# The output product in seven half products for each pair of token tiles

## The diff under test

Tiles go in 17 pairs. Two tiles' left halves and right halves (512 columns each) form a 2x2 block matrix, and `w_out` another. The first two pairs are multiplied as before, while GpSimd folds the weights: differences and sums of their quarters, which are split into high and low parts as well. The other 15 pairs take seven half products in place of eight (a half product: 4 blocks of rows, 512 columns, 12 matmuls). For that GpSimd makes four sums of the turned quarters, `S1` to `S4`; VectorE and GpSimd add up the products (`part_2`, `part_3`, ...) before the gate and the input are applied. Turned quarters are copied out of PSUM by ScalarE before they are split. The root mean square of mixer D is now summed inside ScalarE's squares and applied by ScalarE, and its gain is folded into the last quarter of the weights' rows. The two tiles of the next pair are turned behind the first and the second product, and their rows are mixed a pair ahead. Stores go out on SyncE's queue.

The diff, cut to its core:

```diff
+OUT_PIECES = [(h, m) for pair in range(2) for h in range(2) for m in (pair, pair + 2)]
...
+def output_pairs(eng):
+
+    pairs = N_TOK // P // 2
+    with eng.Fori(2, pairs - 4) as n:
+        yield n
+    for p in range(pairs - 4, pairs):
+        yield p
...
+            for p in output_pairs(sp):
+                t = p * 2
+                ahead(sp, t * (P * DM * 4), (t + 1) * (P * DM * 4), *((t + b) * (P * n) for b in (4, 5, 6, 7) for n in (4, 4 * W_GRP, 8 * W_GRP, 4 * P1_W)))
+                if more(t + 4):
+                    sp.wait_ge(turned, t * 2 + 6)
+                    load_tail(t + 4, 0)
+                for s in range(2):
+                    sp.wait_ge(sent[s], p * 16)
+                    load_x(t + s, s)
+                if more(t + 5):
+                    sp.wait_ge(turned, t * 2 + 8)
+                    load_tail(t + 5, 1)
+                for n in (6, 7):
+                    if more(t + n):
+                        sp.wait_ge(on_done, t + n - 1)
+                        sp.wait_ge(conv_done, t + n - 1)
+                        load_mix(t + n, n % 2)
+                store(t, 0, p)
+                store(t + 1, 1, p)
...
+            def norm(t, s):
+                pool.wait_ge(sq_done, t + 1)
+                pool.tensor_tensor(ve[s], ss[s], eps, ALU.add).then_inc(ve_done, 1)
+                pool.wait_ge(ve_done, t + 1)
+                pool.tensor_tensor(r[s], ve[s], half_pow, ALU.pow).then_inc(r_done, 1)
 
             def join(t, s):
+                begun_a, begun_d = (g_ad[:, n, :] if isinstance(t, int) and t == 0 else mix[s][:, 3 * n, :] for n in range(2))
+                pool.wait_ge(tail_in[s], (t - s) * (TAIL_LOADS * 8) + TAIL_LOADS * 16)
+                pool.tensor_tensor(mix[s][:, 0, :], ya[s], begun_a, ALU.mult)
+                pool.tensor_tensor(mix[s][:, 2, :], mix[s][:, 2, :], yc[s], ALU.mult)
+                pool.wait_ge(conv_done, t + 1)
+                pool.tensor_tensor(mix[s][:, 1, :], conv[s], mix[s][:, 1, :], ALU.mult)
+                pool.wait_ge(on_done, t + 1)
+                pool.tensor_tensor(mix[s][:, 3, :], normed_rows(t, s), begun_d, ALU.mult).then_inc(mixed, 1)
...
+            def fold(m, which):
+                out, a, b = ((r11[m], r12[m], r11[m]), (r_t3[m], r22[m], r12[m]), (r22[m], r22[m], r11[m]), (r21[m], r21[m], r22[m]))[which]
...
+                    pool.wait_ge(t_sum, 4 * m + 3)
+                pool.tensor_tensor(out, a, b, ALU.subtract).then_inc(t_sum, 1)
+
+            def sum_first(q):
+                pool.wait_ge(copied, q * 4 + 3)
+                pool.tensor_tensor(slot(S3), slot(A11), slot(A21), ALU.subtract).then_inc(s_sum, 1)
+                pool.wait_ge(copied, q * 4 + 4)
+                pool.tensor_tensor(slot(A21), slot(A21), slot(A22), ALU.add).then_inc(s_sum, 1)
+
+            def sum_second(q):
+                pool.wait_ge(s_sum, q * 4 + 2)
+                pool.wait_ge(lo_done, split_at(q, "first"))
+                pool.tensor_tensor(slot(A11), slot(A21), slot(A11), ALU.subtract).then_inc(s_sum, 1)
+
+            def sum_last(q):
+                pool.wait_ge(s_sum, q * 4 + 3)
+                pool.wait_ge(lo_done, split_at(q, "a12"))
+                pool.tensor_tensor(slot(A12), slot(A12), slot(A11), ALU.subtract).then_inc(s_sum, 1)
...
+            for p in output_pairs(pool):
+                a, b = p * 2 + 4, p * 2 + 5
+                if more(a):
+                    norm(a, 0)
+                if not prompt(p):
+                    sum_first(p + 1)
+                if more(b):
+                    norm(b, 1)
+                if not prompt(p):
+                    sum_second(p + 1)
+                if more(a):
+                    join(a, 0)
+                if not prompt(p):
+                    sum_last(p + 1)
+                pool.wait_ge(u3_done, p + 1)
+                pool.wait_ge(p5_kept, p + 1)
+                pool.tensor_tensor(part_2, part_2, part_b, ALU.add).then_inc(u4_done, 1)
+                pool.tensor_tensor(part_b, part_3, part_b, ALU.add).then_inc(c22_done, 1)
+                if more(b):
+                    join(b, 1)
...
             def square(t, s):
                 act.wait_ge(o_sum, t + 1)
-                act.wait_ge(ss_done, t + 1)
-                act.activation(o_sq[:, :], o[:, :], ACT.Square).then_inc(sq_done, 1)
+                for h in range(NH):
+                    cols = slice(h * HD, h * HD + HD)
+                    last = act.activation(od[s][:, 1, cols], od[s][:, 0, cols], ACT.Square, accum_out=ss[s][:, h:h + 1])
+                last.then_inc(sq_done, 1)
+
+            def scale(t, s):
+                act.wait_ge(r_done, t + 1)
+                for h in range(NH):
+                    cols = slice(h * HD, h * HD + HD)
+                    last = act.activation(normed_rows(t, s)[:, cols], od[s][:, 0, cols], ACT.Copy, scale=r[s][:, h:h + 1])
+                last.then_inc(on_done, 1)
...
+            for p in output_pairs(act):
+                a, b = p * 2 + 4, p * 2 + 5
+                high(p, "s4")
+                act.wait_ge(p1_mm, p + 1)
+                act.wait_ge(added[0], p * 2 - 1)
+                if begin(p):
+                    act.wait_ge(added[1], 2 * PLAIN)
+                act.activation(part_a, bank_x[:, :], ACT.Copy).then_inc(p1_kept, 1)
+                if not prompt(p):
+                    turn_copy(p + 1, 0)
+                    turn_copy(p + 1, 1)
+                if more(a):
+                    square(a, 0)
+                if not prompt(p):
+                    turn_copy(p + 1, 2)
+                    turn_copy(p + 1, 3)
+                if more(b):
+                    square(b, 1)
+                if not prompt(p):
+                    high(p + 1, "first")
+                if more(a):
+                    scale(a, 0)
+                if not prompt(p):
+                    high(p + 1, "a12")
+                if more(b):
+                    scale(b, 1)
+                act.wait_ge(p5_mm, p + 1)
+                act.wait_ge(added[1], p * 2)
+                act.activation(part_b, bank_x[:, :], ACT.Copy).then_inc(p5_kept, 1)
+                if not prompt(p):
+                    high(p + 1, "second")
+                    high(p + 1, "a22")
...
+            def half_product(out, name, right_hi, right_lo):
+                hi, lo = (blocks(a) for a in left[name])
+                for k in range(K4):
+                    pe.matmul(out[:, :], hi[:, k, :], right_hi(k), start=(k == 0), stop=False)
+                    pe.matmul(out[:, :], hi[:, k, :], right_lo(k), start=False, stop=False)
+                    last = pe.matmul(out[:, :], lo[:, k, :], right_hi(k), start=False, stop=(k == K4 - 1))
+                return last
...
-                    product(pe, ps_y[s][h][:, :], lambda k: y_hi[s][:, k, :], lambda k: y_lo[s][:, k, :],
-                            lambda k: w_hi[:, k, cols], lambda k: w_lo[:, k, cols]).then_inc(mm, 1)
-                    if h == 0:
-                        prepare_next(turn, t, s)
...
+            pe.wait_ge(t_lo_done, 8)
+            pe.wait_ge(plain_read, 4 * PLAIN - 3)
+            for p in output_pairs(pe):
+                pe.wait_ge(lo_done, split_at(p, "first"))
+                pe.wait_ge(p5_kept, p)
+                half_product(bank_x, "a11", *weights(0, 0)).then_inc(p1_mm, 1)
+                if not prompt(p):
+                    turn(p * 2 + 2, 0, after_copy(p + 1, 0))
+                pe.wait_ge(u3_done, p)
+                half_product(bank_v, "s3", *weights(0, 1)).then_inc(p7_mm, 1)
+                if not prompt(p):
+                    turn(p * 2 + 3, 1, after_copy(p + 1, 2))
+                pe.wait_ge(u2_done, p)
+                pe.wait_ge(lo_done, split_at(p, "second"))
+                half_product(bank_z, "s2", *folded(T2)).then_inc(p6_mm, 1)
+                pe.wait_ge(c11_done, p)
+                if begin(p):
+                    pe.wait_ge(plain_read, 4 * PLAIN - 2)
+                half_product(bank_y, "a12", *weights(1, 0)).then_inc(p2_mm, 1)
+                pe.wait_ge(p1_kept, p + 1)
+                half_product(bank_x, "s1", *folded(T1)).then_inc(p5_mm, 1)
+                pe.wait_ge(c21_done, p)
+                if begin(p):
+                    pe.wait_ge(plain_read, 4 * PLAIN)
+                pe.wait_ge(lo_done, split_at(p, "a22"))
+                half_product(bank_w, "a22", *folded(T4)).then_inc(p4_mm, 1)
+                pe.wait_ge(c12_done, p)
+                pe.wait_ge(lo_done, split_at(p, "s4"))
+                half_product(bank_q, "s4", *weights(1, 1)).then_inc(p3_mm, 1)
...
+            def scale_and_add(part_of, s, h, n):
+                cols = slice(h * 512, h * 512 + 512)
+                dve.tensor_tensor(part_of, part_of, gate[:, cols], ALU.mult).then_inc(gated, 1)
+                dve.wait_ge(gated, n)
+                dve.tensor_tensor(x[s][:, cols], part_of, x[s][:, cols], ALU.add).then_inc(added[s], 1)

+            def low(q, name):
```

(240 more changed lines are left out.)

378 lines of the change are left out of this document (211 added, 167 removed).

## The computation

```python
yA = from_heads(attn_fn(q, k, v)) * jax.nn.silu(gA)
yB = short_conv(bB, cB, hB, conv_l) * jax.nn.silu(gB)
yC = fourier_mix(uC) * jax.nn.silu(gC)
oD, s_f, s_b = gla_mixer(...)          # ends in rms_norm(o_f + flip(o_b), gn)
yD = oD * jax.nn.silu(gD)
y = jnp.concatenate([yA, yB, yC, yD], axis=-1) @ w_out_l
return x + gate * y, k, v, s_f, s_b
```

## The kernel as it stood

| what | us |
|---|---|
| time, median of 3 runs | 2571.87 (2569.47 to 2573.07) |
| the profiled execution's own time | 2567.47 |
| its span | 2565.8 |
| TensorE busy, whole span | 2388.5 (93%) |
| VectorE busy | 1382.7 (54%) |
| ScalarE busy | 984.5 (38%) |
| GpSimd busy | 877.3 (34%) |
| granted TensorE clock, mean share of full speed | 0.97 |

### One profiled run, no edit

The page is one execution under the profiler, slowest core; times in us unless marked ns, Lnnn a source line. Parts: engine busy times, 40 slices in busy tenths (PEclk is TensorE's granted clock), DMA queues, the critical chain, the costliest instruction groups (busy, mean ns, idle before and its releaser), DMA issues. The chain is left out here.

```text
span 2565.8 us, 52845 instructions
## 1 busy us (share of the span) xinstructions
PE 2388.5 (93%) x18504; PEld 1946.0 (76%) x18504; DVE 1382.7 (54%) x2723; ACT 984.5 (38%) x2047; POOL 877.3 (34%) x1170
## 2 busy tenths in 40 slices
PE   3999999999999969899999977999999996999999
PEld 0788888888888857688888856777777774888887
DVE  2543434343443428555555535667676766666665
ACT  1545454444545433222222214556565553111110
POOL 2233232323333220433333343333333333444443
PEclk8999999999999979999999988999999998999999
DMA  7755555555555443222222248787677787666663
GB/s 285 173 127 115 130 117 128 124 116 130 120 125 117 106 142 101 53 76 72 74 74 70 70 116 169 172 177 166 155 166 167 189 240 246 226 208 218 203 220 132
DMA packets 283982, 373.13 MB, mean 145 GB/s; under 512 B 54790, under 2 KB 213574, under 8 KB 282172
## 3 DMA queue, kind: packets, MB, share of 16 engines
q1 hardware_dynamic: 271756, 350.30, 53.3%
q10 hardware_dynamic: 11487, 19.85, 2.2%
q0 software_dynamic: 592, 0.99, 0.2%
HBM read 249.36 MB, written 121.66 MB: 145 GB/s over the span
## 5 line engine op out<-in xcount | busy, mean ns | idle before, releaser
L271 PE MATMUL p_ps_m<-p_w_hi,p_h_hi 128*128 128x512 f32 x1088 | 434.9, 400 | 6.9 <-DVE p_h_lo L1010 6.3
L272 PE MATMUL p_ps_m<-p_w_lo,p_h_hi 128*128 128x512 f32 x1088 | 425.7, 391 | 0.0
L273 PE MATMUL p_ps_m<-p_w_hi,p_h_lo 128*128 128x512 f32 x1088 | 425.6, 391 | 0.0
L271 PEld LDWEIGHTS p_ps_m<-p_w_hi,p_h_hi 128*128 128x128 f32 x1088 | 205.3, 189 | 48.4 <-issue 6.6
L273 PEld LDWEIGHTS p_ps_m<-p_w_hi,p_h_lo 128*128 128x128 f32 x1088 | 205.2, 189 | 45.1
L272 PEld LDWEIGHTS p_ps_m<-p_w_lo,p_h_hi 128*128 128x128 f32 x1088 | 205.6, 189 | 39.6
L271 PE MATMUL o_ps_y<-o_w_hi,o_y_hi 128*128 128x512 f32 x544 | 215.6, 396 | 5.0 <-DVE o_w_lo L2603 5.0
L272 PE MATMUL o_ps_y<-o_w_lo,o_y_hi 128*128 128x512 f32 x544 | 212.6, 391 | 0.0
L273 PE MATMUL o_ps_y<-o_w_hi,o_y_lo 128*128 128x512 f32 x544 | 212.6, 391 | 0.0
L690 POOL TENSOR_TENSOR p_la<-p_la,p_cum 128x512 f32<-128x512 f32 x34 | 43.8, 1287 | 378.3 <-ACT p_cum L732 374.1
L2352 DVE COPY l_p_t<-a_ps_t 128x512 f32<-128x512 f32 (+1 forms) x136 | 91.5, 673 | 113.9 <-PE a_ps_t L2160 113.8
(11 more groups left out here) (398 smaller groups left out, 5944.6 us busy)
## 6 DMA issues: line engine op xcount, KB each, us to landing
a_scan<-s_scan SPq DMA_DIRECT2D x68, 258.0 KB, 6.3
s_scan<-b_w_raw SPq DMA_DIRECT2D x136, 128.0 KB, 2.4
a_kv<-s_kv SPq DMA_DIRECT2D x68, 256.0 KB, 9.1
l_v_win<-s_p SPq DMA_DIRECT2D x132, 128.0 KB
b_xr<-in_x_sample SPq DMA_DIRECT2D x32, 512.0 KB, 6.3
b_xt<-in_x_sample_t SPq DMA_DIRECT2D x32, 512.0 KB, 7.0
o_x<-in_x_sample SPq DMA_DIRECT2D x32, 512.0 KB, 4.8
out_y_sample<-o_y ACTq DMA_DIRECT2D x32, 512.0 KB, 3.8
```

What stands on the lines that cost most here:

```text
L271: pe.matmul(out, left_hi(k), right_hi(k), start=(k == 0), stop=False)
L272: pe.matmul(out, left_hi(k), right_lo(k), start=False, stop=False)
L273: last = pe.matmul(out, left_lo(k), right_hi(k), start=False, stop=(k == K8 - 1))
```

## On the chip

Slower: a run takes 1.8% more time than it did.

The change made the kernel slower, by 1.8%: 2619.24 us median (2609.25 to 2622.66, 4 runs) beside 2570.67 us for the kernel before, ratio 1.0183, 95% interval 1.0168 to 1.0198. The profiled execution has a span of 2617.0 us, 51.2 us more than before. Ahead of the output stage little moved: the first turn of a tile begins at 2152.64 us, before it began at 2151.13 us.

What follows compares the result with a forecast made beforehand. The prediction took TensorE to set the last stage's pace, with VectorE and GpSimd hardly keeping up. A gain of 23 to 30 us, against some 6 us at the switch and 3 us at the tail, gave likeliest 2550 us, range 2530 to 2574.

Steps and rivals of the forecast that it cites:

- TensorE's part: Last stage: 84 matmuls of 0.227 us and two turns, 20.8 us a pair in place of 23.5, for 15 of 17 pairs.
- VectorE's row: VectorE's work in a pair of tiles: from 16.0 us to about 19.5 to 22.5 us, against TensorE's 20.8 us.
- GpSimd's row: GpSimd's work in a pair: from 10.7 us to 17 to 20 us, with six wider sums and two small products less.
- the loop with the turns: GpSimd's work in a pair stands in a loop with the turns, the ScalarE copies and the splits; no separate time given.
- The pair: Expected time of a seven-product pair in the last stage: 21.5 to 22 us, 23 to 30 us gained in all.
- The switch: First two pairs also carry eight weight folds with their splits: an estimated 6 us of waiting.
- The tail: Last pair ends on a longer row of VectorE sums: some 3 us lost.
- The rival named: GpSimd and VectorE slow each other to 23.5 us a pair; start and tail pure loss, 2581 us; no chance of its own.
- The likeliest time: Whole kernel: 2550 us, range 2530 to 2574; faster 0.77, same 0.11, slower 0.12.

## Afterwards

### Why the prediction was wrong

The main cause, shown by runs: VectorE and GpSimd held each other up in SBUF when both of VectorE's operands lay there (a 512-wide operation took 0.69 us with GpSimd idle and up to 1.77 us beside it), and the change gave each of them more such operations than the shorter pair has room for. Each was stretched by the other, TensorE's turns came to wait on both, and a pair of tiles took 25.5 us where it had taken 23.55 us. With GpSimd's six sums of a pair cut to 64 columns, one of VectorE's untouched gate products fell from 1.56 to 0.69 us and its row from 24.4 to about 21 us, a pair took 20.97 us, and the kernel 2558.9 us, less than before the change. With the whole computation, but three gate products reading PSUM, it took 2597.4 us in place of 2619.2 us. This conflict is what cost the middle pairs their gain; a second loss, at the switch from the first two pairs to those of seven half products, is explained only in part.

Point by point:

- **TensorE's part was right.** Seven half products with two turns were forecast at 20.8 us a pair. The last pair, which has no turns, took 19.2 us, and with GpSimd's sums on 64 columns the middle pairs (13 of the 15, without the first and the last) took 20.8 to 21.5 us.
- **VectorE's row was mis-sized, and this is the step that failed.** It was forecast at 19.5 to 22.5 us a pair, with an SBUF product or split at 0.95 us at the most. But that 0.95 us, read from the add into the output, was a mean of two cases: 0.69 us while GpSimd was idle, and 1.21 us beside a 256-wide GpSimd operation. The change moved most of them into the second case, and put 512-wide GpSimd sums there too, beside which the same operation takes 1.67 to 1.77 us. The row came to 24.4 us, of which an estimated 18.2 us was work.
- **GpSimd's row likewise.** It was forecast at 17 to 20 us and came to 20.6 to 23.3 us; undisturbed, the rows give about 16.0 us. The forecast named the loop with the turns, but priced no waiting in it.
- **The pair was forecast at 21.5 to 22 us** for a gain of 23 to 30 us in all. The 13 middle pairs took 25.54 us and lost 25.9 us. Of the 4.7 us over 20.8, the waits for the turns are 2.9 us in the mean; matmuls that followed such waits at the lower clock (granted 0.50, which is 1.2 GHz; 0.43 us from one to the next in place of 0.23) add 1.2 us; the remaining 0.6 us is not accounted for. The forecast had no term for the clock.
- **The switch was forecast at 6 us and cost 26.7 us**: 16.8 us until the third pair begins and 9.9 us in it. Of the 16.8 us, 1.5 us lie ahead of the stage. With GpSimd's folds of the weights on 64 columns the kernel was 10.5 us faster; with tile 2's split and tile 6's row moved forward it was 4.8 us faster, which the intervals do not tell from nothing, since other waits took the place of those removed. In the 50 us from 2150 us on, VectorE was busy for 44.0 us of the changed kernel. What the rest of the 26.7 us hangs on stays open.
- **The tail** was forecast at 3 us. From the end of the last matmul to the end of the span it is 7.4 us, before it was 5.2 us: 2.2 us, nearly right.
- **The rival named** (the two engines slow each other until a pair takes 23.5 us again, 2581 us) was the right mechanism, stopped too early: nothing in the waits ties a pair to the old length, and it took 25.5 us. Its start and tail were too small as well, 9 us against 28.9 us measured.
- **The likeliest time** was put at 2550 us; the forecast's own terms add up to 2551 to 2558 us. That slip is small beside the 69 us by which it missed.

What the two engines need one after the other can be added up from rows, as an estimate: VectorE's operations with both operands in SBUF, and GpSimd's, each at its undisturbed time, in us a pair.

| kernel | VectorE | GpSimd | sum | pair measured |
|---|---|---|---|---|
| before | 6.3 | 7.3 | 13.6 | 23.55 (TensorE's pace) |
| GpSimd's pair sums on 64 columns | 12.7 | 7.8 | 20.5 | 20.97 (TensorE's pace: 20.8) |
| three gate products read PSUM | 10.6 | 13.6 | 24.2 | 23.76 |
| gate products on 64 columns | 10.8 | 13.6 | 24.4 | 23.28 |
| the change | 12.7 | 13.6 | 26.3 | 25.54 |

In the last three the pair is 0.4 to 1.1 us under the sum, so a part of an operation's time does pass beside the other engine's, and the sum tells large differences, not small ones. One kernel does not fit: with GpSimd's sums on 64 columns and a power of 1.0 us or more in front of each, the sum is 20.5 us if a power does not count, a pair took 23.76 us and the kernel 2592.1 us. There VectorE's row was as short as without the powers, about 21 us, and GpSimd was busy for 21.5 us a pair: VectorE waited for GpSimd's product sum and was late with a split that a turn waits for. So the length of GpSimd's row counts as well. How the 4.7 us over TensorE's pace divide between the two was not settled, and no run moved that split to another place in VectorE's row.

### What to carry to other kernels

When TensorE's work is cut, add up for the new, shorter round what VectorE (two SBUF operands) and GpSimd must read from SBUF, at undisturbed times, as if they were one engine; if that sum is above TensorE's new pace, expect the pair near the sum and not at the pace. Three kernels here came within 1.1 us of it; one, held by the order of its waits, did not, so the waits have to be followed too. A mean duration from the old trace is no price for an operation that meets another engine: look at the single cases, here 0.69 and 1.21 us. An operand left in PSUM, where the bank can be spared, takes an operation out of that sum: three of them were worth 21.8 us here.

### What the runs showed of the hardware

- VectorE's 512-wide two-operand operations took 0.68 to 0.69 us with one operand in PSUM, whatever GpSimd did; with both in SBUF 0.69, up to 1.21 or up to 1.77 us, by whether GpSimd was idle, or ran a 256-wide or a 512-wide operation. A product of 64 columns took 0.66 us in the mean and 0.22 us at best, so this is waiting for the other's operation, and not a lower rate. The Trainium skill, page "SBUF — State Buffer", section "Who interferes with whom", says the same: a VectorE instruction with two SBUF inputs contends with a GpSimd instruction that reads SBUF, for a port pair that one of them locks, and one with at most one SBUF input, outside the two-port modes, which a `tensor_tensor` doesn't have, is free of it. The traces here agree.
- The wait is a little shorter than the other's operation. From 2315.64 to 2317.90 us GpSimd's 256-wide products began every 1.13 us with one 512-wide VectorE operation to each, against 0.73 + 0.69 = 1.42 us for the two undisturbed; with GpSimd's 512-wide sums, from 2336.33 to 2339.74 us, it was 1.70 us against 1.98.
- GpSimd's power on 128x4 numbers, 1.0 us, left VectorE's 0.69 us operations at 0.69 us beside it (with a power in front of each narrow sum, one ran from 2366.25 us inside a power that was recorded from 2365.62 to 2367.08 us), but was itself held up, to 1.46 us there and 1.66 us at most.
- The clock fell after some of these waits and not after others. Two stretches of the changed kernel, each just behind waits of 0.8 and 1.78 us in one turn (columns as in the first line; the clock is PEclk):

```profile
core 0: us, PE busy (x) PEld busy (x) DVE busy (x) ACT busy (x) POOL busy (x), PEclk, DMA share, GB/s
...
2346.00:2351.00 5.00, 4.55 (x13) 3.77 (x14) 4.24 (x6) 3.82 (x20) 3.49 (x4) 0.50 0.82 273
...
2396.00:2400.00 4.00, 2.10 (x13) 1.69 (x14) 3.84 (x6) 2.10 (x11) 0.40 (x2) 1.00 0.70 270
```

In the first, at 0.50 (1.2 GHz), matmuls follow each other at 0.43 us, in the second, at 1.00 (2.4 GHz), at 0.23 us. The pair with the drop took 26.7 us, the one without it 23.9 us. Why one wait brings a drop and a like one doesn't stays open.
